# The output projection's first pass moved between the slots of the attention, in a one-layer decoder step on eight cores

### What does this kernel compute?

```python
def sink_attend(q, k, v, bias, valid, sinks):
    logits = einsum(q, k) * HEAD_DIM ** -0.5 + bias          # masked outside the window of 128
    m = maximum(max(logits), sink)
    p = exp(logits - m)
    probs = p / (sum(p) + exp(sink - m))
    return einsum(probs, v)

def trunk_layer(x, c, attend, ...):                           # D = 2048, D_FF = 8192
    sh_m, sc_m, gt_m, sh_f, sc_f, gt_f = split(silu(c) @ w_ada + b_ada, 6)
    h = rmsnorm(x, g_pre_mix) * (1 + sc_m) + sh_m
    q, k, v, gu, gv = split(h @ w_in)
    attn_out = attend(q, k, v)                                # sliding window, 16 heads on 2 key heads
    gmlp_out = gmlp_spatial_gate(gelu(gu), gelu(gv), ...)
    merged = concat(rmsnorm(attn_out, g_attn_out), rmsnorm(gmlp_out, g_gmlp_out))
    x = x + gt_m * rmsnorm(merged @ w_out, g_post_mix)        # x1
    h = rmsnorm(x, g_pre_ff) * (1 + sc_f) + sh_f
    f = square(relu(h @ w_ff1)) @ w_ff2
    return x + gt_f * rmsnorm(f, g_post_ff)
```

### What does the change do?

Sixteen groups of the output projection (all output rows for the first 512 tokens) are issued in slots 22 to 37 of the attention, one a slot, all into PSUM bank 7; the scores use three banks in turn instead of four. The ring's order of units changes, eight units of the projection come through the ring and a copy of unit 3 goes into a place made by cutting the DMA scratch to 8192 bytes. Two of the ada units move from before the FFN into it. The sink becomes a column of the score matrix: the first column of the previous block's keys and the first row of its values are zero, and the bias of that column is the sink. x1 lies in other tiles and is stored by SyncE after FFN groups. The last stage has four token pieces instead of three, and the last piece adds x1 in SBUF and stores plainly.

```diff
-    nc = bass.Bass("TRN2", target_bir_lowering=False)
+    nc = bass.Bass("TRN2", target_bir_lowering=False, dynamic_dma_scratch_size=8192)
...
-    WX = [sb("WX%d" % i, 11792 + 2048 * i, [UNITW], BF16) for i in range(2)]
+    WX = [sb("WX%d" % i, o, [UNITW], BF16) for i, o in enumerate((-2048, 11792, 13840))]
...
-    ADA_AFTER = {4: (16,), 5: (17,), 6: (18,), 7: (19,), 8: (20,), 9: (21, 22), 10: (23, 24), 11: (25, 26), 12: (27,)}
+    ADA_AFTER = {w_: 13 + w_ for w_ in range(3, 13)}
...
-    RINGU += [("a", n_) for n_ in range(28, 42)] + [("o", u_) for u_ in range(4)]
+    RINGU += [("a", n_) for n_ in range(26, 38)] + [("o", 0), ("a", 38), ("o", 1), ("o", 2), ("a", 39)] + [("o", u_) for u_ in range(3, 8)]
...
-    WOL = [(0, None), (1, None), (2, None), (3, None), (4, None), (5, None), (6, (0, 0)), (7, (0, 1)), (1, (1, 7)), (0, (1, 6)),
-           (6, (2, 0)), (7, (2, 1))]
+    WOL = [(u_, pos_out(u_) % 4, pos_out(u_) // 4 + 1) for u_ in range(8)]
+    WOL += [(3, 4, 1), (2, 5, 1), (1, 6, 1)] + [(u_, WOL[7][1], WOL[7][2] + 1 + i_) for i_, u_ in enumerate((0, 7))]
...
+    WBANK = [7] * 16 + [(0, 1, 2, 4, 7)[i_ % 5] for i_ in range(48)]
+    SBANK = (3, 6, 5)
+
+    T_WO = 22
...
-    ADA_SLOT = {2 + 5 * i_ // 2: 28 + i_ for i_ in range(14)}
+    ADA_SLOT = {2 + 5 * i_ // 3: 26 + i_ for i_ in range(12)}
+    ADA_SLOT.update({23: 38, 27: 39})
...
-    TAIL = [(0, 512), (512, 384), (896, 192)]
+    TAIL = [(0, 256), (256, 256), (512, 320), (832, 256)]
...
 SyncE:
-        e.wait_ge(wo_mm, 1)
         e.wait_ge(at_oc, 8)
-        e.wait_ge(sm_mt, 1)
-        e.wait_ge(st_gv, 16)
-        for i in range(10):
+        e.wait_ge(at_pv, NS)
+        for i in range(8):
             e.dma_start(out=xc[i], in_=xT[i * 128:(i + 1) * 128, 0:512]).then_inc(ld_xc[i], 16)
...
+        for kc in range(16):
+            e.wait_ge(f1_mm, 1 + kc // 2)
+            e.dma_start(out=yT[kc * 128:(kc + 1) * 128, 0:512], in_=OTA[kc]).then_inc(st_x1, 16)
+        e.wait_ge(rs_c, 3)
+        e.dma_start(out=yT[:, TP:TM].rearrange("(k p) t -> p k t", p=128), in_=OTC).then_inc(st_xC, 16)
+        e.wait_ge(rs_x, 48)
+        for kc in range(16):
+            e.wait_ge(f1_mm, 9 + kc)
+            e.dma_start(out=yT[kc * 128:(kc + 1) * 128, 512:TP], in_=OTB[:, kc, :]).then_inc(st_x1, 16)
+        o, n = TAIL[3]
+        e.wait_ge(st_x1, 512)
+        e.wait_ge(f1_mm, F1B[8])
+        e.dma_start(out=x1L, in_=yT[:, o:o + n].rearrange("(k p) t -> p k t", p=128)).then_inc(ld_xl, 16)
+        for j in range(4):
+            e.wait_ge(fr_c, 2 * j + 2)
+            e.dma_start(out=yT[512 * j:512 * j + 512, o:o + n].rearrange("(a p) t -> p a t", p=128),
+                        in_=ACC[:, 4 * j:4 * j + 4, o:o + n]).then_inc(st_yl, 16)
...
 GpSimd:
             if f < 4:
-                e.wait_ge(wo_mm, wo_done(2, (2, 3, 6, 7)[f]))
+                e.wait_ge(wo_mm, wo_done(2, 4 + f))
...
+        e.dma_start(out=WX[0], in_=wout_d[3], max_dma_last_dim=4096).then_inc(ld_wx[0], 16)
         e.wait_ge(at_oc, 8)
-        for i in range(2):
-            e.dma_start(out=WX[i], in_=wout_d[4 + i], max_dma_last_dim=4096).then_inc(ld_wx[i], 16)
...
+        e.wait_ge(at_pv, NS)
+        for i in range(1, 3):
+            e.dma_start(out=WX[i], in_=wout_d[3 - i], max_dma_last_dim=4096).then_inc(ld_wx[i], 16)
...
 VectorE:
+        e.tensor_copy(biasP[:, :, 0:1], nsinkP.unsqueeze(2)).then_inc(tab_v, 1)
...
+        e.tensor_copy(KTz, KT).then_inc(kz_v, 1)
...
-                e.tensor_tensor(st[:, 4:8], st[:, 0:4], sinkP[:, 4 * m:4 * m + 4], ALU.add).then_inc(at_ea, 1)
...
-            e.tensor_tensor(st[:, 12:16].unsqueeze(2), po[:, :, 64:65], st[:, 4:8].unsqueeze(2), ALU.add).then_inc(at_dn, 1)
-            e.wait_ge(at_dn, t + 1)
-            e.reciprocal(st[:, 12:16], st[:, 12:16]).then_inc(at_rc, 1)
+            e.reciprocal(st[:, 12:16].unsqueeze(2), po[:, :, 64:65]).then_inc(at_rc, 1)
...
-            ffn1_square(j)
...
+            e.tensor_tensor(y_, y_, x1L[:, 4 * j:4 * j + 4, :], ALU.add).then_inc(fr_c, 1)
...
 ScalarE:
-                e.wait_ge(at_ea, t + 1)
-                e.activation(st[:, 4:8], st[:, 4:8], AF.Exp).then_inc(at_es, 1)
...
         for t in range(NS + 2):
+            if T_WO < t <= T_WO + 16:
+                out_evict(t - T_WO - 1)
...
-            e.activation(sq1[i % 4][:, 0:n], OT[:, kc, o:o + n], AF.Square).then_inc(x1_sq, 1)
-            e.dma_start(out=yT[kc * 128:(kc + 1) * 128, o:o + n], in_=OT[:, kc, o:o + n]).then_inc(st_x1, 16)
+            e.activation(sq1[i % 4][:, 0:n], x1_of(i), AF.Square).then_inc(x1_sq, 1)
...
+            e.wait_ge(f1_a, j + 1)
+            e.activation(HID[:, j, 0:512], rl[j % 2], AF.Square).then_inc(f1_v, 1)
...
 TensorE:
+        def scores_bank(t, half):
+            if half == 0 and t >= 2:
+                e.wait_ge(at_mx, mx_before(t - 1))
+            if half == 1 and t >= 1:
+                e.wait_ge(at_mx, mx_before(t - 1) + (2 if t <= NP else 1))
...
-                    x = e.matmul(bank[:, cb:cb + 256], lh, KT[hp, qo - 128:qo + 128], start=True, stop=True)
+                    e.matmul(bank[:, cb:cb + 128], lh, KTz[hp, qo - 128:qo], start=True, stop=True)
+                    x = e.matmul(bank[:, cb + 128:cb + 256], lh, KT[hp, qo:qo + 128], start=True, stop=True)
...
+            if 1 <= it < 16:
+                e.wait_ge(wo_sq, it)
...
             if t in ADA_SLOT:
-                ada_unit(ADA_SLOT[t], 7)
+                if t > T_WO:
+                    e.wait_ge(at_oc, (t - 9) // 4 + 1)
+                ada_unit(ADA_SLOT[t], 7 if t < T_WO else 6)
+            if T_WO <= t < T_WO + 16:
+                if t == T_WO:
+                    e.wait_ge(ada_ev, 38)
+                    e.wait_ge(at_oc, 4)
+                else:
+                    wo_sumsq(t - T_WO - 1)
+                out_group(t - T_WO)
```

More of the change, by code:

```diff
@@ L165, in build_program @@
     RAs = sb("RAs", 21088, [64])
-    OT = sb("OT", 22736, [16, TM])
-    WX = [sb("WX%d" % i, 11792 + 2048 * i, [UNITW], BF16) for i in range(2)]
[L168 to L171, removed]
+    OTA = [sb("OTA%d" % i, 22736 + 512 * i if i < 9 else 36424 + 512 * (i - 9), [512]) for i in range(16)]
+    OTB = sb("OTB", 27344, [16, 512])
+    OTC = sb("OTC", 21264, [16, TS])
+    WX = [sb("WX%d" % i, o, [UNITW], BF16) for i, o in enumerate((-2048, 11792, 13840))]
+    xc = [sb("xc%d" % i, 16144 + 512 * i if i < 8 else 35536, [512]) for i in range(9)]
+    xC = sb("xC", 20240, [16, TS])
+    sqC = sb("sqC", 20240, [16, TS], BF16)
+    tmC = sb("tmC", 20240, [16, TS])
     sqo = [sb("sqo%d" % i, 49360 + 256 * i, [512], BF16) for i in range(3)]
@@ L493, in pool @@
-        for f in range(70):
+        for kind, u in RINGU[pos_ada(26):]:
+            if kind == "a":
+                ada_load(u)
+            else:
+                ring_load(pos_out(u), wout_d[u])
+        e.dma_start(out=WX[0], in_=wout_d[3], max_dma_last_dim=4096).then_inc(ld_wx[0], 16)
+        e.wait_ge(at_oc, 8)
+        e.wait_ge(at_pv, NS)
+        for i in range(1, 3):
+            e.dma_start(out=WX[i], in_=wout_d[3 - i], max_dma_last_dim=4096).then_inc(ld_wx[i], 16)
+        for i, (u, slot, _) in enumerate(WOL[11:13]):
+            e.wait_ge(wo_mm, (wo_done(1, 7), wo_done(2, 0))[i])
+            e.dma_start(out=ring[slot], in_=wout_d[u], max_dma_last_dim=4096).then_inc(ld_ring[slot], 16)
@@ L494, in pool @@
+        for f in range(72):
             ffn_load(f)
-        e.wait_ge(st_x1, 784)
-        for ti in range(2):
+        e.wait_ge(st_x1, 512)
+        e.wait_ge(st_xC, 16)
+        for ti in range(3):
             o, n = TAIL[ti]
[L498 to L505, removed]
+            for j in range(8):
+                e.wait_ge(fr_u, 16 * ti + 2 * j + 2)
+                e.dma_start(out=yT[256 * j:256 * j + 256, o:o + n].rearrange("(a p) t -> p a t", p=128),
+                            in_=ACC[:, 2 * j:2 * j + 2, o:o + n], accum_op=ALU.add).then_inc(st_y, 16)
@@ L508, in dve, with ada_evict @@
     def dve(e):
-        def ada_evict(n, bank, last=None, col=0):
+        def ada_evict(n, bank):
             u = ada_order[n]
-            e.wait_ge(ada_mm, (n if last is None else last) + 1)
-            e.tensor_tensor(modT[:, 2 * u:2 * u + 2, :], pair(ps[bank][:, col:col + 34]),
+            e.wait_ge(ada_mm, n + 1)
+            e.tensor_tensor(modT[:, 2 * u:2 * u + 2, :], pair(ps[bank][:, 0:34]),
                             badaT[:, 2 * u:2 * u + 2].unsqueeze(2).broadcast_to([128, 2, 17]), ALU.add).then_inc(ada_ev, 1)
@@ L643, in dve @@
         e.tensor_copy(V[:, 9, :, 0:64], ps[6].bitcast(BF16)[:, 128:256].rearrange("p (k d) -> p k d", k=2)).then_inc(v_cp, 1)
+        e.wait_ge(v_cp, 4)
+        e.tensor_copy(KTz, KT).then_inc(kz_v, 1)
+        e.wait_ge(kz_v, 1)
+        for part in (KTz[:, 0:TP].rearrange("p (a b) -> p a b", b=128)[:, :, 0:1], KTz[:, TM:TM + 1].unsqueeze(2)):
+            i = e.memset(part, 0.0)
+        i.then_inc(kz_v, 1)
         for s_ in range(1, 9):
```

(56 more changed lines are left out.)

284 lines of the change are left out of this document (129 added, 155 removed).

### What did one profiled run look like?

One profiled execution on the slowest core, in us unless ns is written; L12 is line 12 of the kernel. 1 busy time (PEld: TensorE's weight loads), 2 busy tenths in 40 slices (PEclk: granted clock), 3 DMA queues, 4 the chain that ended last, 5 costly groups with the idle time before them and its releaser, 6 DMA issues.

```text
span 1703.8 us, 31535 instructions; the slowest of 8 cores (1695.1 to 1703.8 us)
## 1 busy us (share of the span) xinstructions
PE 1484.8 (87%) x11764; PEld 853.1 (50%) x11764; DVE 603.8 (35%) x1518; ACT 440.8 (26%) x977; POOL 155.3 (9%) x200
## 2 busy tenths in 40 slices
PE   2356999896669997589999999999999999999982
PEld 0134887455455585274444444444444444444442
DVE  0052054338881145531002332422423323324354
ACT  2343133345652355441231001011010010010132
POOL 1010032100000000010000000000000000000034
PEclk9987999995557999799999999999999999999996
DMA  9999888997666489349445454454453354444049
GB/s 204 225 165 157 168 121 136 147 147 129 109 116 113 105 217 207 97 68 162 75 80 94 69 88 69 74 100 75 75 98 67 65 95 75 75 75 75 1 71 140
DMA packets 105490, 188.64 MB, mean 111 GB/s; under 512 B 10704, under 2 KB 25920, under 8 KB 105344
## 3 DMA queue, kind: packets, MB, share of 16 engines
q0 software_dynamic: 79600, 153.63, 56.5%
q1 hardware_dynamic: 16768, 24.09, 5.4%
q10 hardware_dynamic: 8976, 8.92, 1.5%
HBM read 312.93 MB, written 18.31 MB: 194 GB/s over the span
## 4 chain that ended last, share of the span: by engine, by line
PE 74%; DMA 11%; DVE 6%; issue 4%; ACT 2%; ACTq 1%; SPq 1%; DVEq 0%; POOL 0%; another core or an unknown queue 0%; POOLq 0%
PE ps L1459 28%; PE ps L1447 26%; PE ps L1243 7%; PE ps L1388 6%; DMA ring<-wada_u 5%; PE ps L1251 4%; DVE S L673 2%; DMA XT<-xT 2%; DMA fring<-wff_u 2%; DMA ring<-win_u 1%; ACTq L1029 1%; PE ps L1155 1%; PE ps L1472 0%; PE ps L1372 0%; SPq L367 0%
## 5 line engine op out<-in xcount | busy, mean ns | idle before, releaser
L1459 PE MATMUL ps<-HID,fring 128*128 128x512 bf16 (+3 forms) x3072 | 482.8, 319 | 0.0
L1459 PEld LDWEIGHTS ps<-HID,fring 128*128 128x128 bf16 x3072 | 238.6, 98 | 236.8 <-issue 1.5
L1447 PE MATMUL ps<-MTA,fring 128*128 128x512 bf16 (+2 forms) x1600 | 273.1, 315 | 9.7 <-DMA fring<-wff_u 5.8
L1447 PE MATMUL ps<-GU,fring 128*128 128x512 bf16 (+2 forms) x1600 | 271.0, 313 | 0.0
L831 DVE TENSOR_TENSOR ACC<-ps,ACC 128x512 f32<-128x512 f32 (+2 forms) x336 | 170.9, 533 | 241.1 <-PE ps L1459 241.1
L1092 ACT ACTIVATE rl<-ps 128x512 f32<-128x512 f32 (+2 forms) x200 | 84.8, 457 | 654.6 <-PE ps L1447 653.5
L776 DVE TENSOR_TENSOR HID<-rl 128x512 bf16<-128x512 f32 (+2 forms) x200 | 98.5, 519 | 383.5 <-ACT rl L1092 383.5
L1447 PEld LDWEIGHTS ps<-MTA,fring 128*128 128x128 bf16 x1600 | 126.2, 98 | 126.7 <-issue 14.1
L1447 PEld LDWEIGHTS ps<-GU,fring 128*128 128x128 bf16 x1600 | 126.4, 98 | 116.9 <-issue 2.7
L1243 PE MATMUL ps<-ring,HT 128*128 128x256 bf16 (+1 forms) x1008 | 113.5, 275 | 2.2 <-ACT GU L916 2.2
L459 POOL DMA_DIRECT2D fring<-wff_u x64 | 47.4, 741 | 721.5 <-PE ps L1459 364.0
(11 more groups left out here) (190 smaller groups left out, 1195.5 us busy)
## 6 DMA issues: line engine op xcount, KB each, us to landing
fring<-wff_u POOLq DMA_DIRECT2D x64, 1024.0 KB, 8.7
ring<-wada_u POOLq DMA_DIRECT2D x42, 1024.0 KB, 17.2
ring<-win_u POOLq DMA_DIRECT2D x12, 1024.0 KB, 20.2
ring<-wout_u POOLq DMA_DIRECT2D x10, 1024.0 KB, 13.1
XT<-xT SPq DMA_DIRECT2D x16, 608.0 KB, 37.0
fring<-wada_u POOLq DMA_DIRECT2D x6, 1024.0 KB, 8.7
xc<-xT SPq DMA_DIRECT2D x16, 256.0 KB, 15.5
yT<-OT ACTq DMA_DIRECT2D x16, 256.0 KB, 14.8
```

The source lines that it names most:

```text
L1447: i = e.matmul(ps[FBANK[(1, G)]][:, 0:n], w[:, kc, j % 2, :], tiles_of(MTA if kc < 8 else MTG, kc % 8, (o, n)), start=kc == 0, stop=kc == 15)
L1459: i = e.matmul(ps[FBANK[(2, G)]][:, 0:n], w[:, k8, (m % 4) * 128:(m % 4 + 1) * 128], HID[:, (g * 8 + k8) % 16, o:o + n], start=k8 == 0, st ...
```

### How fast was the old version?

| what | value |
|---|---|
| median of 3 runs | 1703.6 us (1702.96 to 1737.02) |
| profiled execution | 1705.53 us, its slowest core's span 1703.8 us |
| cores | 1695.1 to 1703.8 us, mean granted clock 0.925 to 0.929 |
| TensorE busy | 1484.8 us (87%) |
| VectorE, ScalarE busy | 603.8 us (35%), 440.8 us (26%) |
| chain that ended last | PE 74%, DMA 11%, DVE 6%, issue 4%, ACT 2% |
| DMA | 188.64 MB moved |
| busy share of the 16 DMA engines in 40 equal slices, in tenths | 9999888997666489349445454454453354444049 |

### Did it help?

The kernel now needs 3.7% less time.

The changed kernel takes 1643.99 us (median of 4 runs, 1632.23 to 1705.5) against 1703.43 us; the ratio is 0.9629 with a 95% interval of 0.9546 to 0.9712, about 60 us less. One of its runs (1705.5 us) had one die at a lower clock and is left out of the ratio; the three others are 1632.23, 1638.32 and 1649.66 us. In these three the median of the eight cores' spans is 1626.8, 1625.3 and 1626.2 us, against 1700.9 us in the profiled execution of the kernel before: 75 us less. The kernel's time is that of its slowest core, so the two figures differ.

A forecast was written before the change was run, and what follows sets the result against it. VectorE was taken to limit the attention (busy 105.59 of 119.00 us), TensorE the projection's first pass behind it. Savings of 25 + 5 + 19 + 9 - 8 = 50 us gave 1654 us, 8 in 10 between 1632 and 1685.

The forecast's parts named there:

- The first pass between the slots: In the attention's last slots: sixteen groups fill TensorE's idle time (12 us) and raise its clock, together 25 us saved.
- The sink column: In the attention: two small VectorE operations fewer per slot, at most 11 us over twenty-two slots, taken as 5 us.
- The entry to the FFN: Between 641.3 and 747 us: x1's store moved to SyncE and four fewer reloaded units save 19 of 31 idle us.
- The end: Behind TensorE's last work, 28.80 us: dropping the last piece's accumulating store saves 9 us.
- New waits: One bank for sixteen groups, x loaded only when the attention ends, less time for DMA: cost 8 us.
- The way to slower: Half scratch slows early loads, 43 us; eight groups at half clock, 31 us: 1728 us; chance of slower 0.07.

### Why was the prediction right, and where its steps were not?

The forecast was 1654 us (1632 to 1685), 50 us less than before; measured are 1643.99 us, 60 us less. The main cause of the gain is in the attention: the 36 slots and the output projection's first pass take 167.4 us instead of 208.7 (stretches are medians of the eight cores unless a core is named). With the first pass put back behind the attention and all else of the change kept, they take 191.8 us, so running it between the slots is worth 24.4 us. The other 17 us are there without any mixing. Their cause is the sink, a constant term of each softmax, which is now a column of the score matrix and no longer work of its own: the kernel before with only that work left out had its slots shortened by 18.7 us. The second cause is who stores x1, the residual between attention and FFN, and when: with its stores given back to ScalarE the second and third pass and the entry to the FFN take 24.3 us more.

**The first pass between the slots, forecast at 25 us (12 of idle time, the rest clock): right in mechanism and size.** Putting it back behind the slots costs 24.4 us by the median of the cores. On core 5, where it is 27.8 us, 11.6 are idle time of TensorE and 16.2 are the same work done faster; the granted clock of the slots it ran in is 1.00 with it and 0.56 without. With products that nobody reads put into fourteen slots in its place, 25 us of them, the clock of these slots rose to 0.90 and the 36 slots grew by 4.4 us, so added TensorE work alone raises the clock, without the rest of the interleaving. A mixed prompt slot, timeline of TensorE on core 5 of the changed kernel (start us, us, engine line op, idle before):

```profile
486.51 0.62 PE L1356 MATMUL ps<-ident_b,Pb 128*128 128x128 bf16 x8
...
487.62 0.38 PE L1403 MATMUL ps<-sqo,ones_b 128*128 128x512 bf16 x1 [0.25 <-ACT sqo L1020]
487.86 1.89 PE L1421 MATMUL ps<-MTA,ring 128*128 128x512 bf16 x8
489.58 1.89 PE L1421 MATMUL ps<-GU,ring 128*128 128x512 bf16 x8
491.40 0.25 PE L1321 MATMUL ps<-KcT,QS 64*32 64x128 bf16 x4
```

The eight transposes take 0.62 us. On core 5 of the kernel before they took 1.01, and TensorE waited before them for VectorE's copies:

```profile
430.77 1.01 PE L1307 MATMUL ps<-ident_b,Pb 128*128 128x128 bf16 x8 [0.59 <-DVE PTs L697]
```

The one wait of the mixed slot, 0.25 us, is for the squares of the projection's group before (0.32 us in the next slot), so that one PSUM bank for all sixteen groups costs little.

**The sink column, forecast at 5 us: the term that was mis-sized most.** The step counted VectorE's two small operations at the mean duration of its instructions (0.25 us) in twenty-two slots, at most 11 us, and took half of that. The kernel before with only the sink's additions and exponential left out ran its 36 slots in 128.8 us instead of 147.6 and took 20 us less in all. They stood in all 32 prompt slots, not in twenty-two, and VectorE, which limits these slots, was busy with them for 12.2 us on core 5. The other 6.5 of the 18.7 us on that core are beyond their busy time: they were links of a chain from VectorE to ScalarE and back that also held a buffer. In the changed kernel 16.1 us of it show when the first pass stands behind the slots.

**The entry to the FFN, forecast at 19 us from two lines of the chain (21.11 us for weights, 18.41 us in ScalarE's queue): it gave 24.8 us, and one of its two reasons was misread.** The chain's DMA step starts at the issue of the load, not where TensorE began to wait. The timeline of TensorE on the slowest core before shows the last projection group, the first FFN product, and the true loss further on:

```profile
659.41 1.04 PE L1388 MATMUL ps<-GU,ring 128*128 128x256 bf16 x8
662.69 1.89 PE L1447 MATMUL ps<-MTA,fring 128*128 128x512 bf16 x8 [2.03 <-DMA fring<-wff_u]
...
688.59 0.37 PE L1397 MATMUL ps<-sq,ones_b 128*128 128x256 bf16 x1 [11.78 <-ACT sq L1028]
```

TensorE lost 2.03 us to those weights, and the changed kernel still loses 2.11 us there. The 18.41 us were real: ScalarE stood in the issue of one store, and TensorE idled 11.78 us behind it. Only this store is held, of 49 on each core; it stands directly behind the samples' store of 512 KB in pieces of 256 bytes, while others took 0.34 us at a DMA share of 1.03:

```profile
661.29 0.49 ACTq L1029 DMA_DIRECT2D yT<-OT  x1
667.39 0.39 ACTq L1085 DMA_DIRECT2D yT<-OT  x1
...
669.06 18.81 ACTq L1029 DMA_DIRECT2D yT<-OT  x1
```

From the first FFN product to the steady FFN the time fell from 102.4 to 77.7 us. On core 5, where it fell by 26.8 us, TensorE's idle time in it fell from 31.7 to 10.6 us, and its waits for ScalarE's squares of x1 from 25.0 to 7.6; the rest is a clock of 0.96 instead of 0.85. With the same early stores issued by ScalarE the stretch took 92.8 us, issued early by SyncE 83.7. So 9.1 us go with the engine that issues them, together with the place of the samples' store, which came last on SyncE, and 6.0 with the time at which they are issued. Of the 9.6 us left between 102.4 and 92.8, core 5 shows a wait of 3.9 us for ScalarE's ReLU that is gone and one of 1.7 us for its modulation that is new; the parts (squares of the hidden layer on ScalarE, the order of modulation and ReLU, fewer units reloaded) were not run alone.

**The end, forecast at 9 us: right.** The last token piece is no longer added in HBM. The stretch from the steady FFN to the end fell by 8.5 us on core 5, with two more ada units in it; behind TensorE 17.00 us are left of 28.80. The chain of the changed kernel at its end, on the slowest core (start us, us, what):

```profile
1639.01 1.15 DVE ACC L919
...
1640.25 1.23 DVE ACC L921
1641.47 1.15 DVE ACC L919
...
1642.71 1.23 DVE ACC L921
```

VectorE now scales and adds a piece in 2.4 us and plain stores follow; the accumulating stores by GpSimd that ended the kernel before are off the chain.

**New waits, forecast at 8 us: 4.7 us appeared, in passes 2 and 3, and not all for the reason given.** The second and third pass of the projection went from 77.8 to 82.4 us. The forecast named one bank for the sixteen groups, x loaded only when the attention ends, and less time for DMA. x does come later: on core 5 VectorE waits 12.1 us for it in these passes, 6.1 before. But with the first pass behind the attention VectorE waits for no x at all, and they still took 85.2 us. Traffic beside them matters, since the stores of x1 moved back there made them 91.6 us (issued by ScalarE) and 89.2 us (by SyncE). TensorE's waits in them on core 5, nearly all for ScalarE's squares of finished groups, are 3.6 us before, 5.6 in the changed kernel and 7.9 with the first pass behind; what makes ScalarE late was not isolated.

**Not in the forecast: the input projection, 7 us less.** With the ada units spread singly over the ring it takes 217.5 us (median of the six cores at full clock) instead of 224.4. On core 5 before, the chain held a step of 23.79 us for an input unit, of which TensorE lost 4.67 us, and 1.61 us for an ada unit just before; after there is neither:

```profile
329.57 0.95 PE L1155 MATMUL ps<-siluT,ring 128*128 128x17 bf16 x32 [1.61 <-DMA ring<-wada_u]
335.20 5.08 PE L1251 MATMUL ps<-HT,ring 128*128 128x512 bf16 x16 [4.67 <-DMA ring<-win_u]
```

This was read from the two traces and not run alone.

**The way to slower, half the DMA scratch (43 us) and a low clock in eight of the mixed slots (31 us), together 1728 us: neither came.** The kernel before with half the scratch alone measured 1.0012 of its time (1.0001 to 1.0023), 2 us more and not 43; and the mixed slots ran at a clock of 0.99 to 1.00.

**That the sum fits the time is in part luck.** The sink, the entry and the input projection gave 12, 6 and 7 us more than the forecast had, and the new waits cost 3 less: the median core gained 75 us, half as much again as the 50 forecast. The kernel's time shows 60 of it, since the slowest core sets it, and in the profiled execution (1649.66 us) two cores lost 17 us to a clock of 0.81 during the input projection. In the fastest run, 1632.23 us, the kernel gained 71 us.

### What carries over to other kernels?

Where one engine limits a stage and TensorE idles at the low clock, dense TensorE work of the next stage costs far less inside it than behind it: 61 us of projection cost 37 us here (61 less 24.4), and on core 5 16.2 of 27.8 us saved came by the clock and not by idle time. Price a small operation on the engine that limits a stage by the number of times it really runs, and then by the chain it stands in: here the sink's work cost 18.7 us for 12.2 us of that engine's busy time. Leave it out once and measure. Issue bulk stores from an engine that has nothing else to do, and not beside loads that are waited for (24.3 us here); look at each issue's own duration, since one of 49 took 18.8 us here and most took 0.34. A DMA step in a chain begins at the issue, so look at what the waiting engine lost before counting it (2.03 of 21.11 us, 4.67 of 23.79). Where a few cores are slowed at random, compare the median core as well: it agreed within 1.5 us over three runs whose times spread by 17.

### What did the runs show of the hardware that was not expected?

- 25 us of products that nobody reads, put into the attention's last 14 slots, lengthened these slots by 3.5 us on core 5 and the 36 slots by 4.4 us by the median of the cores; the granted clock of these slots rose from 0.56 to 0.90. In the sample slots before, TensorE was busy 18.45 of 19.30 us and the granted clock was 0.50.
- In the profiled execution the granted clock of cores 2 and 3 was 0.81 from 163 to 265 us, in the input projection, with TensorE busy all the time; the other cores, the two of the same die among them, had 1.00 there. It cost these two cores 17 us. The third slowest core took 1631.0 us, so without this loss the run would have come near the fastest of the three (an estimate from the cores' spans).
- Issuing one 128 KB store held ScalarE for 18.81 us before and 18.92 us in the kernel with its stores given back, directly behind a store of 512 KB in pieces of 256 bytes in the same queue; other issues of such stores took 0.34 us, also at a DMA share of 1.03.
